# Reordering the attention phase of a two-layer decoder trunk: transposes, copies of probabilities, output products, and the first loads

## The edit

No arithmetic is added or taken away. The first weight unit is loaded in four parts of 512 KB, with the second tile of x between them, and the table of constants is loaded in three parts, of which the cosines and sines stand ahead of unit 1. PE multiplies the first half of unit 0 before it transposes tile 1 of x. The transposes of q and k stand in other places among the projections of units 1 and 2, and in turns 3, 5 and 7 behind the projection. ACT copies the transposed probabilities before the exponentials of the turn. Turns 20 and 21 of PE get products of the output (tile 0, pairs 4 to 6), and only pair 7 of tile 0 is left behind the last head.

```diff
--- before.py
+++ after.py
@@ -379,7 +379,8 @@
             sem(n) for n in ("ident_in", "const_in", "small_in", "ln_in", "gdn_in", "out_done"))
         slot_full = [sem(f"slot_full{i}") for i in range(SLOTS + len(HELD))]
         x_half = [sem(f"x_half{t}") for t in range(NT)]
-        first_in = [sem(f"first_in{i}") for i in range(2)]
+        first_in = [sem(f"first_in{i}") for i in range(4)]
+        turns_in = sem("turns_in")
         init = sem("init")
         own_act, own_dve = sem("own_act"), sem("own_dve")
         x_ready = sem("x_ready")
@@ -545,15 +546,29 @@
 
 
             sp.dma_start(ident, a["const"][:, 0:P]).then_inc(ident_in, 16)
-            for t in range(NT):
+            src = rows(a["ab_w_in"][0], slice(0, HALF))
+
+            def load_x(t):
                 sp.dma_start(x[:, t], a["x"][0, t * P:(t + 1) * P, :]).then_inc(x_half[t], 16)
-            src = rows(a["ab_w_in"][0], slice(0, HALF))
-            for i in range(2):
-                sp.dma_start(ring[:, slot_att(0), 4 * i:4 * i + 4], src[:, 4 * i:4 * i + 4]).then_inc(first_in[i], 16)
-            sp.dma_start(const[:, P:], a["const"][:, P:]).then_inc(const_in, 16)
+
+            def load_first(i):
+                js = slice(2 * i, 2 * i + 2)
+                sp.dma_start(ring[:, slot_att(0), js], src[:, js]).then_inc(first_in[i], 16)
+
+            load_x(0)
+            load_first(0)
+            load_first(1)
+            load_x(1)
+            load_first(2)
+            load_first(3)
+            turn_at, rest_at = COLS["cos"][0], COLS["iota"][0]
+            sp.dma_start(const[:, turn_at:rest_at], a["const"][:, turn_at:rest_at]).then_inc(turns_in, 16)
+            load_att(1, rows(a["ab_w_in"][0], slice(D, D + HALF)))
+            sp.dma_start(const[:, P:turn_at], a["const"][:, P:turn_at]).then_inc(const_in, 16)
+            sp.dma_start(const[:, rest_at:], a["const"][:, rest_at:]).then_inc(const_in, 16)
             for g in range(2):
                 for w in range(3):
-                    if g or w:
+                    if g or w > 1:
                         load_att(3 * g + w, rows(a["ab_w_in"][0], slice(w * D + g * HALF, w * D + (g + 1) * HALF)))
             early = (0,)
             load_unit(0, 3 * OWN)
@@ -694,10 +709,15 @@
 
             def attention():
                 pe.wait_ge(ident_in, 16)
-                for t in range(NT):
-                    transpose_x(0, t)
+                transpose_x(0, 0)
                 order = [(0, 0), (0, 1), (0, 2), (1, 0), (1, 1), (1, 2)]
                 qk = [n for n in range(6) if order[n][1] < 2]
+
+                def first_x(t, j):
+                    if t and j >= 4:
+                        pe.wait_ge(xT_last, 1)
+                    else:
+                        pe.wait_ge(xT_sb, 2 * t + j // 4 + 1)
 
                 def project(n, t, js=range(DJ)):
                     if js[0] == 0:
@@ -709,8 +729,9 @@
                                 pe.wait_ge(v_sb, 2 * (n // 3 - 1) + t + 1)
                     for j in js:
                         if n == 0:
-                            xT_ready(0, j)
-                            pe.wait_ge(first_in[j // 4], 16)
+                            first_x(t, j)
+                            if j % 2 == 0:
+                                pe.wait_ge(first_in[j // 2], 16)
                         last = mm(psum[4 + t][:], xT[:, j, t * P:(t + 1) * P], ring[:, slot_att(n), j],
                                   start=(j == 0), stop=(j == DJ - 1))
                     if js[-1] == DJ - 1:
@@ -766,16 +787,21 @@
                                   start=(c == 0), stop=(c == PAIRS - 1))
                     return last
 
-                for n in range(3):
-                    for t in range(NT):
-                        project(n, t)
-                    if n:
-                        for t in range(NT):
-                            transpose_qk(n - 1, t)
+                project(0, 0, range(0, 4))
+                transpose_x(0, 1)
+                project(0, 0, range(4, DJ))
+                project(0, 1)
+                for t in range(NT):
+                    project(1, t)
+                    transpose_qk(0, t)
+                project(2, 0)
+                for t in range(NT):
+                    transpose_qk(1, t)
+                project(2, 1)
 
                 for s in range(TURNS):
-                    if s in (3, 5, 7, 9):
-                        transpose_qk(3 + (s - 3) // 4, (s - 3) // 2 % 2)
+                    if s == 9:
+                        transpose_qk(4, 1)
                     if head_at(s) is not None and s % 2 == 0:
                         scores(head_at(s) // 2)
                     if head_at(s - 5) is not None and s % 2:
@@ -784,6 +810,8 @@
                         transpose_p(head_at(s - 3))
                     if s < 12:
                         project(3 + s // 4, s // 2 % 2, range(4 * (s % 2), 4 * (s % 2) + 4))
+                        if s in (3, 5, 7):
+                            transpose_qk(3 + (s - 3) // 4, (s - 3) // 2 % 2)
                     elif s < 20:
                         if s == 14:
                             pe.wait_ge(v_sb, 4)
@@ -794,10 +822,16 @@
                                 att_ready(6 + h)
                         i = s - 12
                         output(i // 4, i // 2 % 2, range(2 * (i % 2), 2 * (i % 2) + 2))
-                pe.wait_ge(oT_sb, PAIRS)
-                for t in range(NT):
-                    for h in range(2):
-                        output(t, h, range(PAIRS // 2, PAIRS)).then_inc(mix_ps, 1)
+                    else:
+                        if s == 20:
+                            pe.wait_ge(oT_sb, PAIRS - 1)
+                        output(0, s - 20, range(PAIRS // 2, PAIRS - 1))
+                for h in range(2):
+                    if h == 0:
+                        pe.wait_ge(oT_sb, PAIRS)
+                    output(0, h, range(PAIRS - 1, PAIRS)).then_inc(mix_ps, 1)
+                for h in range(2):
+                    output(1, h, range(PAIRS // 2, PAIRS)).then_inc(mix_ps, 1)
 
             def router(layer):
                 pe.wait_ge(small_in, 32)
@@ -1277,11 +1311,19 @@
 
                 for t in range(NT):
                     evacuate_qkT(0, t)
-                for t in range(NT):
-                    evacuate_v(0, t)
+                evacuate_v(0, 0)
                 for t in range(NT):
                     evacuate_qkT(1, t)
+                evacuate_v(0, 1)
                 for s in range(TURNS):
+                    if s == 9:
+                        evacuate_qkT(3, 1)
+                    m = head_at(s - 3)
+                    if m is not None:
+                        act.wait_ge(pT_ps, m + 1)
+                        if m >= 2:
+                            act.wait_ge(o_ps, m - 1)
+                        copy(pT[:, m % 2], psum[2][:, 0:384]).then_inc(pT_sb, 1)
                     n = head_at(s)
                     if n is not None:
                         act.wait_ge(max_sb, n + 1)
@@ -1290,20 +1332,14 @@
                            accum_out=row_sum[:, b, 0:1]).then_inc(exp_sb, 1)
                         do(s_sb[:, b, P:3 * P], s_sb[:, b, P:3 * P], ACT.Exp, scale=-1.0, bias=neg_max[:, b, 1:2],
                            accum_out=row_sum[:, b, 1:2]).then_inc(exp_sb, 1)
-                    if s in (3, 5, 7, 9):
-                        evacuate_qkT(2 + (s - 3) // 4, (s - 3) // 2 % 2)
                     if s in (10, 12):
                         evacuate_v(1, (s - 10) // 2)
-                    m = head_at(s - 3)
-                    if m is not None:
-                        act.wait_ge(pT_ps, m + 1)
-                        if m >= 2:
-                            act.wait_ge(o_ps, m - 1)
-                        copy(pT[:, m % 2], psum[2][:, 0:384]).then_inc(pT_sb, 1)
                     m = head_at(s - 4)
                     if m is not None and m % 2:
                         act.wait_ge(o_ps, m + 1)
                         copy(oT[:, m // 2], psum[O_BANK][:, 0:SEQ]).then_inc(oT_sb, 1)
+                    if s in (3, 5, 7):
+                        evacuate_qkT(2 + (s - 3) // 4, (s - 3) // 2 % 2)
 
             def moe(layer):
                 evacuate_xT(1 + 2 * layer)
@@ -1570,7 +1606,7 @@
 
             def attention():
                 last_xT(0)
-                dve.wait_ge(const_in, 16)
+                dve.wait_ge(turns_in, 16)
                 cos = k("cos").rearrange("p (t a h d) -> p t a h d", t=NT, a=1, h=1)
                 sin = k("sin").rearrange("p (t a h d) -> p t a h d", t=NT, a=1, h=1)
                 def rotate(i):
@@ -1593,6 +1629,7 @@
 
                 for i in range(4):
                     rotate(i)
+                dve.wait_ge(const_in, 32)
                 for s in range(TURNS):
                     n = head_at(s)
                     if n is not None:
```

## What the kernel has to compute

```python
def attention_mixer(x, w_in, w_out, cos, sin):
    bsz, seq, _ = x.shape
    h = (x @ w_in).reshape(bsz, seq, 3, AB_HEADS, HEAD_DIM)
    h = jnp.moveaxis(h, 1, 3)
    q = apply_rope(h[:, 0], cos, sin)
    k = apply_rope(h[:, 1], cos, sin)
    v = h[:, 2]
    o_a = moba_attention(q[:, :N_HEADS_A], k[:, :N_HEADS_A], v[:, :N_HEADS_A])
    o_b = dilated_attention(q[:, N_HEADS_A:], k[:, N_HEADS_A:], v[:, N_HEADS_A:])
    o = jnp.concatenate([o_a, o_b], axis=1)
    return jnp.swapaxes(o, 1, 2).reshape(bsz, seq, AB_OUT) @ w_out

def reference(...):
    for layer in range(DEPTH):          # DEPTH = 2
        mix = attention_mixer(...) if layer % 2 == 0 else gdn_mixer(...)
        x = layer_norm(DEEPNORM_ALPHA * x + mix, mix_ln_g[layer], mix_ln_b[layer])
        ffn = moe_ffn(x, router_w, router_bias, moe_w1[layer], moe_w3[layer], moe_w2[layer])
        x = layer_norm(DEEPNORM_ALPHA * x + ffn, ffn_ln_g[layer], ffn_ln_b[layer])
```

## Where the time went without the edit

| | |
|---|---|
| median of 3 runs | 1366.76 us |
| profiled execution, span | 1364.7 us |
| PE busy | 1130.7 us (83%) |
| DVE busy | 402.2 us (29%) |
| ACT busy | 231.4 us (17%) |
| moved from and to memory | 461.36 MB, mean 338 GB/s |
| chain that ended last | PE 47%, DMA 44%, DVE 4%, ACT 2% |

### Profiler output for the unedited kernel

One profiled execution on the slowest core, in us unless ns is written; L12 is line 12 of the kernel. 1 busy time (PEld: TensorE's weight loads), 2 busy tenths in 40 slices (PEclk: granted clock), 3 DMA queues, 4 the chain that ended last, 5 costly groups with the idle time before them and its releaser, 6 DMA issues.

```text
span 1364.7 us, 34053 instructions
## 1 busy us (share of the span) xinstructions
PE 1130.7 (83%) x14903; PEld 711.0 (52%) x14903; DVE 402.2 (29%) x1111; ACT 231.4 (17%) x616; POOL 12.8 (1%) x28
## 2 busy tenths in 40 slices
PE   8999789877776877859999999989987677687794
PEld 4444355544444545538888558435554444454552
DVE  1254522211111111133468744042221111111123
ACT  0133211100010010123533124111111001000011
POOL 0000000000000000010000000000000000000000
PEclk9999999998899889989999999999999999988998
DMA  9924599999999999993335334589999999999995
GB/s 355 381 104 174 229 392 426 428 426 424 429 425 424 427 428 423 426 395 123 123 123 158 98 116 165 229 352 389 424 428 428 424 429 425 425 428 427 424 424 244
DMA packets 63150, 461.36 MB, mean 338 GB/s; under 512 B 3824, under 2 KB 4000, under 8 KB 30320
## 3 DMA queue, kind: packets, MB, share of 16 engines
q1 hardware_dynamic: 62256, 458.01, 81.9%
q0 software_dynamic: 832, 2.46, 0.5%
HBM read 459.41 MB, written 1.05 MB: 337 GB/s over the span
## 4 chain that ended last, share of the span: by engine, by line
PE 47%; DMA 44%; DVE 4%; ACT 2%; SPq 1%; issue 1%; DVEq 0%
DMA ring<-in_moe_w 41%; PE bank L988 8%; PE bank L884 8%; PE bank L714 6%; PE bank L1064 4%; PE bank L1211 4%; PE bank L842 3%; PE bank L898 3%; DMA arena<-in_moe_w 3%; PE bank L765 2%; PE bank L865 2%; SPq L494 1%; ACT arena L1241 1%; PE bank L1167 1%; DMA ring<-in_ab_w_in 1%
## 5 line engine op out<-in xcount | busy, mean ns | idle before, releaser
L884 PE MATMUL bank<-ring,arena 128*32 128x128 f32 x4544 | 161.1, 298 | 112.5 <-DMA ring<-in_moe_w 99.7
L884 PEld LDWEIGHTS bank<-ring,arena 128*32 128x32 f32 x4544 | 140.5, 116 | 129.2 <-DMA ring<-in_moe_w 86.1
L884 PE MATMUL bank<-arena 128*32 128x128 f32 x3520 | 120.4, 292 | 62.6 <-DMA arena<-in_moe_w 47.7
L884 PEld LDWEIGHTS bank<-arena 128*32 128x32 f32 x3520 | 105.6, 114 | 75.0 <-DMA arena<-in_moe_w 50.2
L1241 ACT ACTIVATE arena<-bank 128x256 f32<-128x256 f32 (+4 forms) x179 | 75.6, 424 | 354.8 <-PE bank L855 137.7
L842 PE MATMUL bank<-x,pick 128*32 128x256 f32 x1024 | 130.0, 637 | 0.0
L1758 DVE SCALAR_TENSOR_TENSOR gated<-gated,bank 128x128 f32<-128x128 f32 x64 | 18.4, 288 | 375.2 <-ACT gated L1323 375.2
L988 PE MATMUL bank<-xy,ring 128*128 128x256 f32 x512 | 115.5, 383 | 0.0
L988 PEld LDWEIGHTS bank<-xy,ring 128*128 128x128 f32 x512 | 96.7, 192 | 14.5 <-issue 1.6
L898 PE MATMUL bank<-ring,hT 128*32 128x256 f32 x1632 | 99.3, 384 | 1.6 <-DMA ring<-in_moe_w 1.6
L1323 ACT ACTIVATE gated<-bank 128x128 f32<-128x128 f32 x64 | 17.8, 278 | 437.6 <-PE bank L884 437.6
(11 more groups left out here) (244 smaller groups left out, 955.3 us busy)
## 6 DMA issues: line engine op xcount, KB each, us to landing
ring<-in_moe_w SPq DMA_DIRECT2D x122, 2048.0 KB, 40.2
arena<-in_moe_w SPq DMA_DIRECT2D x66, 2048.0 KB, 40.0
ring<-in_gdn_w_in SPq DMA_DIRECT2D x12, 2048.0 KB, 9.6
ring<-in_ab_w_in SPq DMA_DIRECT2D x5, 2048.0 KB, 20.9
ring<-in_gdn_w_out SPq DMA_DIRECT2D x4, 2048.0 KB, 8.8
held<-in_moe_w SPq DMA_DIRECT2D x2, 2048.0 KB, 19.5
ring<-in_ab_w_out SPq DMA_DIRECT2D x2, 2048.0 KB, 24.0
xy<-in_moe_w SPq DMA_DIRECT2D x2, 2048.0 KB, 14.3
```

The source lines that it names most:

```text
L884: last = mm(psum[5][h * CAP:(h + 1) * CAP, m * FH:(m + 1) * FH], xeT[:, j], slot_tile(slots[m])[:, j, h // 2 * SEQ + h % 2:(h // 2 + 1) * ...
```

## A guess before measuring

The prediction took PE to bound the attention, with its savings moving the end equally; 7.8 us of waits and gaps plus 1.2 us at the start less 1 us gave 8.0 us, so 1358.8 us, range 1356.3 to 1361.8 us.

## Timing with the edit

Run time went down by 0.81%.

| | before | after |
|---|---|---|
| median | 1366.54 us (4 runs, 1366.18 to 1367.35) | 1354.65 us (4 runs, 1353.15 to 1357.26) |
| ratio to before | | 0.9919, 95% interval 0.9904 to 0.9934 |
| span of the profiled execution | 1364.7 us | 1351.3 us |
| PE busy | 1130.7 us | 1133.2 us |

The kernel is faster by 11.9 us, with an interval of 9.0 to 13.1 us (0.0066 and 0.0096 of 1366.54). The likeliest time had been put at 1358.8 us.

A forecast was written before the change was run, and what follows sets the result against it.

The forecast's parts named there:

- That PE bounds the attention and that its end moves the whole kernel: Attention phase: PE is the limit until about 155 us; what attention saves moves the expert-weight stream and the end equally.
- The removed waits: Attention: reordering removes PE's waits of 2.0, 2.3, 1.7 and 0.8 us and fills about 1 us of gaps, together 7.8 us.
- The deduction of 1 us: Whole change: 1 us taken off the predicted gain for new small waits.
- The DMA gap that stood at 175 to 180 us: Last gap in the expert-weight stream, DMA at 0.70: held back by slots PE frees, so it should move with PE.
- q and k: Attention: moved transposes and unit 2's second tile remove waits of 2.0 (unit 2), 2.3 (rotations) and 0.8 us (first scores).
- The copies of the probabilities: Attention turns: copying the probabilities ahead of the exponentials removes 1.7 us of waits at the value products.
- the gaps at the tail: End of attention: products in turns 20 and 21 fill about 1 us of gaps, estimated from the chain of waits.
- The start: Kernel start: the first product can begin near 7 us instead of 9.52 us, taken as a gain of 1.2 us.
- The two ways that were named: Kernel start: 0.4 us if PE's slow time ends at the same moment, some 2 us if it ends sooner without a gap.
- the sum of 8.0 us: Whole kernel: 7.8 us of waits and gaps plus 1.2 us at the start, less 1 us for new waits.
- The way to a slower kernel: ACT and DVE wait for PE about 0.6 us in 16 head turns, costing 10 us: 1368.8 us; slower by over 0.2%: 0.02.

## Review

### Why the prediction was right in its mechanism and wrong in its size

The main cause of the gain is that PE no longer waits inside the attention, above all on DVE's rotations of q and k. With the transposes of q and k put back to their old places alone, the kernel took 1362.35 us instead of the 1356.02 us of the kernel after in the same set of runs, 6.3 us more, and waits of 2.5, 2.0 and 0.8 us were back. Without any of the changes to the start the kernel still took only 1356.98 us, where the kernel before took 1366.28 us in that set.

**That PE bounds the attention and that its end moves the whole kernel.** Right for the change as a whole. The attention ended 11.65 us earlier (143.86 against 155.51 us), the first slot freed by an expert was refilled 10.9 us earlier, and the DeltaNet's weight loads behind the first layer started 11.73 us earlier. The DMA gap that stood at 175 to 180 us moved with it, to 164 to 168 us.

**The removed waits, put at 7.8 us and cut to 6.8 us by 1 us for new waits.** The sum put 7.8 us on waits that the reordering removes and took 1 us off for new ones. The mechanism was right and the size too small: the 6.8 us measured 8.5 us. From the first rotation to the end of the attention the kernel before takes 136.6 us and the kernel after 128.15 us, 8.5 us less, the same within 0.2 us in the repeated traces. Three errors make it up:

- No new wait appeared. The only one listed inside the attention's turns, 0.3 us, was in the kernel before too. The deduction of 1 us had no row behind it.
- A wait costs more than the profile lists as idle. Waits of 5.3 us on q and k were worth 6.2 us when put back (7.88 us, less 1.69 us of a clock drop). The four transposes of a tile are an example: 0.66 us in the chain right behind a wait, 0.44 us in unbroken work. Three such waits and the 32 instructions behind the longest one, 13.99 us against twice 6.87 us in unbroken work, make up 0.9 us. Why the work behind a wait takes longer is not shown.
- The terms were not cut apart rightly. The copies of the probabilities were put at 1.7 us and are worth 1.2 us (129.36 against 128.15 us when put back). The third of those waits, 0.58 us, is hidden by the products in turns 20 and 21, which by difference bring 1.1 us (8.5 less 6.2 and 1.2), where 1 us was predicted. The rows agree: the gaps at the tail are this 0.58 us and 0.51 us ahead of the last output products, 1.09 us together. So the prediction had the 0.58 us twice, in the 1.7 us and in the 1 us of the tail; the waits listed before come to 7.3 us and not 7.8. So the 6.8 us became 8.5 by 1.0 for the deduction, 1.1 for q and k, 0.1 for the last products, and 0.5 off for the copies.

The rows behind that example, the kernel before and the kernel after (chain of waits: start, us, what):

```profile
71.25 0.66 PE bank L725 x4
```

```profile
67.85 0.44 PE bank L746 x4
```

**The start, put at 1.2 us.** The two ways that were named, about 0.4 us if the slow time ends at the same moment and 2 us if it ends sooner because PE has no gap, treated PE's slow time as a property of the order of work. That step missed: the slow time varies from execution to execution in either order. With the old order the first rotation stood at 18.90 us in one trace and at 16.98 us in another; with the new order, where PE has no gap, at 15.70 to 17.41 us in five. The first pair of traces gives 3.2 us, the two best traces of either order 1.3 us. The Trainium skill, page "TensorE: Matmul & The Clock Gate", Part 1 on the clock gate, says that the number of slow products at a kernel's start differs from run to run of one kernel; the traces agree, with 4.29 and 5.78 us for the same eight instructions. How much of the start reaches the end is not settled. The new start alone, put into the kernel before, gave 1366.09 against 1366.28 us, a ratio of 1.0001 with an interval from 0.9984 to 1.0018. The 1.3 us of the traces lie inside that interval, and zero does too.

**The range of 1356.3 to 1361.8 us.** The step that failed is the sum of 8.0 us, in it the term of the waits: 6.8 us were put and 8.5 us measured. With that and 1.3 us for the start, from the two traces with the shortest slow time of either order, the traces give 9.8 us, or 1356.7 us. The range reaches down to 1356.3 us, so the waits and the start alone do not carry the time out of it. No run ties the remaining 2 us to the first median of 1354.65 us to a step of the prediction. They are within its interval (a gain of 9.0 to 13.1 us) and within the scatter of the rest, and so count as chance; their cause stays open. The range was too narrow for that scatter. Behind the attention one and the same program took between 1205.6 and 1211.4 us in nine traces. Three runs of before within 1.2 us had made the kernel look steadier than it is: a later set of fourteen spread from 1360.97 to 1368.70 us. Repeated in another set, the kernel after took 1356.02 us, 10.6 us below the 1366.66 us of before there.

**The way to a slower kernel**, a wait of 0.6 us in each of 16 turns, did not come. In the chain of the kernel after, PE has no wait on ACT's copies at all. In the program, ACT's copy needs only transposes that PE issues early in the turn, and its exponentials are used by DVE two turns later and by PE three turns later.

### What to carry to other kernels

Where PE is the limit of a stretch, list its waits with their releasers and ask for each what PE could do before the item that waits; here moving the transposes of q and k behind other projections gave 6.2 us without touching any arithmetic. Count each wait in one term only. Count somewhat more than the listed idle time for every wait that goes (5.3 us listed were worth 6.2 us), and deduct for new waits only what a row supports. When a gain lies at the start or is near 1 us, compare marks inside several traces and keep the range as wide as the unchanged part of the program scatters, 6 us here.

### What the runs showed of the hardware that was not expected

- PE's clock can drop soon after a short wait, in some executions only. Behind the same 2.0 us wait, 32 instructions took 13.99 us in three traces and 15.68 us in a fourth, where the granted clock of a stretch of 8 us was 0.79. PE had been busy without a break for 25 us ahead of the wait in that trace. Shorter stretches of it, just behind the wait and later, read:

```profile
40.50:41.00 0.50, 0.50 (x2) 0.23 (x1) 0.47 (x2) 0.00 (x0) 0.00 (x0) 0.50 1.28 508
44.50:45.00 0.50, 0.50 (x3) 0.26 (x2) 0.00 (x0) 0.00 (x0) 0.00 (x0) 1.00 0.92 393
```

  The granted clock is 0.50 in the first and 1.00 in the second. The Trainium skill, page "TensorE: Matmul & The Clock Gate", Part 1, gives the gate two levels, 1.2 and 2.4 GHz; the rows agree, with 0.50 and 1.00 and nothing lasting between, and 0.21 of 8 us are 1.68 us where 1.69 us were lost. The drop in the DeltaNet (0.83 against 1.00 over 10 us) also stands behind a wait of PE, of 1.82 us: all nine traces have this wait, two of them the drop. That the wait is what sets the drop off is not shown.
- The granted clock in the rows does not show the slow start. In the kernel before it reads 1.00 from 0 to 16 us, although the same kind of instruction takes 0.85 us there up to 13 us and 0.43 us later. The row of the kernel before:

```profile
0.00:16.00 16.00, 10.13 (x26) 6.06 (x27) 0.69 (x1) 3.07 (x4) 0.51 (x10) 1.00 0.89 327
```

  Eight small products ahead of x made the transposes of x take 2.33 instead of 3.65 us.
- The part of the kernel behind the attention, the same instructions in every run, scattered by 5.8 us over nine traces. Of this, 1.7 us are a part of the DeltaNet that took 150.9 us in two traces and 149.2 us in seven; in those two the granted clock of 10 us of it was 0.83, in the others 1.00.
